# V tiles spread over the recurrence's end and the first q and k, and a new slot order in the projections

**Trace summary.** The page is one execution under the profiler, slowest core; times in us unless marked ns, Lnnn a source line. Parts: engine busy times, 40 slices in busy tenths (PEclk is TensorE's granted clock), DMA queues, the critical chain, the costliest instruction groups (busy, mean ns, idle before and its releaser), DMA issues.

```text
span 4080.2 us, 54927 instructions; the slowest of 8 cores (4042.1 to 4080.2 us)
## 1 busy us (share of the span) xinstructions
PE 3214.1 (79%) x18884; PEld 1545.3 (38%) x18884; DVE 1770.7 (43%) x2596; ACT 1565.9 (38%) x2184; POOL 1088.6 (27%) x1014
## 2 busy tenths in 40 slices
PE   3788888834978888758888737999999999999980
PEld 2333333311434444434444433444444444444430
DVE  4457767762446666643333353222222222222114
ACT  5588888871046767622333311111111111111104
POOL 1002211116046777513333211121111111111101
PEclk8799989867989999978989858999999999999995
DMA  9522332204366766663434266999999999999969
GB/s 207 127 47 46 60 51 43 43 31 101 88 108 120 130 120 125 118 165 114 171 113 161 80 110 110 170 168 170 167 168 167 171 169 170 168 167 169 169 103 319
DMA packets 352084, 530.98 MB, mean 130 GB/s; under 512 B 138820, under 2 KB 184902, under 8 KB 347462
## 3 DMA queue, kind: packets, MB, share of 16 engines
q0 software_dynamic: 199296, 336.62, 49.6%
q1 hardware_dynamic: 152520, 190.85, 18.4%
HBM read 643.21 MB, written 120.13 MB: 187 GB/s over the span
## 4 chain that ended last, share of the span: by engine, by line
PE 64%; DMA 11%; DVE 8%; ACT 6%; issue 6%; POOL 2%; another core or an unknown queue 1%; SPq 1%; POOLq 0%; DVEq 0%; ACTq 0%
PE psum L1763 11%; PE psum L1744 11%; PE psum L1749 11%; PE psum L468 6%; PE psum L980 4%; PE psum L1281 4%; PE psum L996 3%; DMA wm<-w_mod 3%; PE psum L1293 2%; DMA sgn<-sg_s 2%; PE psum L480 2%; PE psum L1053 2%; DMA out<-yo 2%; PE psum L1313 2%; DMA rpf<-rpbg 2%
## 5 line engine op out<-in xcount | busy, mean ns | idle before, releaser
L1763 PE MATMUL psum<-WD,HT 128*128 128x512 bf16 x2048 | 483.6, 392 | 66.1 <-DMA WD<-w_exp_down 59.6
L1744 PE MATMUL psum<-XT,WG 128*128 128x512 bf16 x2048 | 485.3, 380 | 20.7 <-DVE XT L1791 20.7
L1749 PE MATMUL psum<-XT,WU 128*128 128x512 bf16 x2048 | 484.8, 380 | 0.0
L1806 DVE TENSOR_TENSOR HT<-psum,SG 128x512 bf16<-128x512 f32 x256 | 177.0, 691 | 660.0 <-PE psum L1749 660.0
L1782 ACT ACTIVATE SG<-psum 128x512 f32<-128x512 f32 x256 | 152.9, 597 | 789.2 <-PE psum L1744 789.2
L980 PE MATMUL psum<-xnT,wq 128*128 128x512 bf16 (+1 forms) x1088 | 289.0, 394 | 76.6 <-DMA wq<-w_in 76.6
L1763 PEld LDWEIGHTS psum<-WD,HT 128*128 128x128 bf16 x2048 | 199.9, 100 | 297.9 <-issue 97.4
L1749 PEld LDWEIGHTS psum<-XT,WU 128*128 128x128 bf16 x2048 | 200.6, 98 | 242.8 <-issue 1.9
L1744 PEld LDWEIGHTS psum<-XT,WG 128*128 128x128 bf16 x2048 | 196.1, 98 | 252.3 <-issue 24.8
L1813 DVE SCALAR_TENSOR_TENSOR YE<-psum,gsl,g2b 128x512 f32<-128x512 f32 x128 | 96.0, 750 | 437.0 <-PE psum L1763 437.0
L468 PE MATMUL psum<-xnT,wl 128*128 128x512 bf16 (+1 forms) x1088 | 245.0, 389 | 32.5 <-ACT XIN L521 22.0
(11 more groups left out here) (196 smaller groups left out, 5273.8 us busy)
## 6 DMA issues: line engine op xcount, KB each, us to landing
WG<-w_exp_gate POOLq DMA_DIRECT2D x32, 2048.0 KB, 41.0
WU<-w_exp_up POOLq DMA_DIRECT2D x32, 2048.0 KB, 60.5
WD<-w_exp_down POOLq DMA_DIRECT2D x32, 2048.0 KB, 48.3
VT<-vall_s SPq DMA_DIRECT2D x128, 129.0 KB, 5.8
xin<-x SPq DMA_DIRECT2D x32, 512.0 KB, 8.1
sg_s<-SGT SPq DMA_DIRECT2D x64, 256.0 KB, 2.6
CS<-cos_t SPq DMA_DIRECT2D x64, 256.0 KB, 3.0
CS<-sin_t SPq DMA_DIRECT2D x64, 256.0 KB, 4.1
```

What stands on the lines that cost most here:

```text
L1744: ins = e.matmul(banks[2 + u % 2][:, :], lhsT=wgv[:, k, fc * 128:(fc + 1) * 128], rhs=xtv[:, k, :], start=(k == 0), stop=(k == 7))
L1749: ins = e.matmul(banks[4 + u % 2][:, :], lhsT=wuv[:, k, fc * 128:(fc + 1) * 128], rhs=xtv[:, k, :], start=(k == 0), stop=(k == 7))
L1763: ins = e.matmul(banks[6 + hf][:, :], lhsT=HTv[:, f, s_ * 128:(s_ + 1) * 128], rhs=wdv[:, f % 8, hf * 512:(hf + 1) * 512], start=(f == 0), ...
L1806: e.tensor_tensor(out=HTv[:, f, :], in0=banks[4 + u % 2][:, :], in1=SG[u % 2], op=ALU.mult).then_inc(d_h, 1)
```

**Starting point.**

| | before |
|---|---|
| time, median of 3 runs | 4255.52 us (4093.03 to 4297.48) |
| the profiled execution's own time | 4082.07 us |
| its span, slowest core | 4080.2 us |
| TensorE matmul busy | 3214.1 us (79%) |
| VectorE / ScalarE / GpSimd busy | 43% / 38% / 27% |
| granted TensorE clock, mean of that core | 0.892 |
| last scans and their tail | 888 to 946 us |
| first q and k, then V | 946 to 1135 us |
| attention units | 1135 to 1788 us |
| projections | 1788 to 2386 us |

**Computes.**

```python
xn = modulate(rms_norm(x), sh1, sc1)                 # per core: 4096 latent + 256 context tokens, 1024 wide
yg, xr, q, k, v, gr, gn = split_in(xn @ w_in + b_in) # 7 x 1024 columns
# branch 1: conv, then a gated linear recurrence in both directions
y_rnn = h_lat * gelu(yg)
# branch 2: neighbourhood attention, 16 heads of 64, with rotary embedding and context keys
q4, k4 = axial_rope(q), axial_rope(k)
y_na = neighbourhood_attention(q4, k4, v4, kc4, vc4, na_rpb)
# projections
mix = sigmoid(gr) * (y_rnn @ w_proj_rnn) + sigmoid(gn) * (y_na @ w_proj_na)
x = x + g1 * (mix @ w_out)
xn2 = modulate(rms_norm(x), sh2, sc2)
aff = softmax(xn2 @ w_router)                        # 16 experts
x = x + g2 * expert_choice_moe(xn2, ...)             # 16 experts, 512 tokens each
return rms_norm(x) * final_norm
```

**Patch.** V's work is split. WV now lies where XC was, and GpSimd loads it in the recurrence's last group once the products with XC are done; the q/k weights of the first pair are loaded ahead of it. V's tiles 0 to 19 are computed behind the recurrence's last gate matmuls: VectorE evicts 8 of them between the two scans, 8 between the products that give GY, and 4 after. Tiles 20 to 67 are spread over the 17 tiles of the first pair's q and k, two or three behind each. The memory map of the attention stage is rearranged for it. In the projections, z waits for yr and yn alone, and the gates sgr and sgn have a semaphore of their own, for VectorE; TensorE's slot becomes z, turn, z, out, logits, with logits seven slots back in place of eight; VectorE's becomes mix, norm, turn, affinity, mix, resid; GpSimd's and ScalarE's orders follow. `load_wq`, `store_v`, `v_proj` and `v_evac` move out of the attention stage's functions. Much of the memory map is left out below.

```diff
@@ -408,6 +412,10 @@
                 w.wait_ge(a_lt, LT["m", 2 * i + 1] + 1)
                 e.dma_start(out=sg_d[u // 8, t:t + 2, :, u % 8, :].rearrange("t p c -> p t c"),
                             in_=SGT[i % NSG].rearrange("p (t c) -> p t c", t=2)).then_inc(s_sg[i % NSG], 16)
+            w.wait_ge(d_conv, 8)
+            e.dma_start(out=bvb, in_=binv_d).then_inc(s_bv, 16)
+            for j in range(NV2):
+                store_v(e, w, j)
             for i in range(NSG):
                 w.wait_ge(s_sg[i], 16 * 16)
 
...
+                if j == 7:
+                    w.wait_ge(p_lt, LT["g", 7, 7] + 1)
+                    load_wq(e, w, 0)
+                    w.wait_ge(d_conv, 8)
+                    for i in range(4):
+                        e.memset(VS[i], 1.0).then_inc(q_one, 1)
+                    w.wait_ge(a_xcb, 8)
+                    w.wait_ge(d_ix, 16)
+                    e.dma_start(out=WVv, in_=win_v[:, :, 4 * D:5 * D]).then_inc(s_wv, 16)
...
@@ -506,6 +523,8 @@
                 gates(j, 1, 0)
                 if j < 7:
                     block_gates(j + 1)
+            for j in range(NV2):
+                v_proj(e, w, j)
...
@@ -645,13 +664,23 @@
                 scan(j, 0)
                 if j < 7:
                     conv(j + 1)
+                else:
+                    for v in range(8):
+                        v_evac(e, w, v)
                 scan(j, 1)
                 w.wait_ge(a_lt, LT["g", j, 7] + 1)
                 for c in range(4):
+                    if j == 7:
+                        v_evac(e, w, 8 + 2 * c)
+                        v_evac(e, w, 9 + 2 * c)
                     c0, c1 = NCTX + 1024 * c, NCTX + 1024 * (c + 1)
                     w.wait_ge(q_h, 4 * j + c + 1)
                     gy = GY[j % 2][:, 1024 * c:1024 * (c + 1)]
                     e.tensor_tensor(out=gy, in0=IB[1][:, c0:c1], in1=gy, op=ALU.mult).then_inc(d_yb, 1)
+            for v in range(16, NV2):
+                v_evac(e, w, v)
...
+        mem.off = m_xin2
+        bvb = mem.sb("bvb", 1024)
+        VS = [mem.sb("VS%d" % i, 516, BF16) for i in range(4)]
+        assert mem.off <= m_xin2 + 8704
+        mem.off = m_xc
         WV = mem.sb("WV", 8 * 1024, BF16)
...
+        NV2 = 20
...
@@ -816,6 +845,53 @@
                 else:
                     w.wait_ge(d_yn, n + 1)
 
+        def v_bank(j):
+
+            return (len(LT) + j) % NB if j < NV2 else j % 4
+
+        def v_jobs(X):
+
+            return range(NV2 + X * (68 - NV2) // 17, NV2 + (X + 1) * (68 - NV2) // 17)
+
+        def load_wq(e, w, hp):
+            wv_ = wq[hp % 2].rearrange("p (k n) -> p k n", k=8)
+            w.wait_ge(p_qk, 17 * (hp - 1))
+            for i_, base in enumerate((2 * D, 3 * D)):
+                e.dma_start(out=wv_[:, :, i_ * 128:(i_ + 1) * 128],
+                            in_=win_v[:, :, base + hp * 128:base + (hp + 1) * 128]).then_inc(s_wq[hp % 2], 16)
+
+        def store_v(e, w, j):
+            half, ti = divmod(j, 34)
+            w.wait_ge(d_vp, j + 1)
+            e.dma_start(out=vall_d[ti * 128:(ti + 1) * 128, half * 516:(half + 1) * 516], in_=VS[j % 4]).then_inc(s_vst[j % 4], 16)
+
+        def v_proj(e, w, j):
+            half, ti = divmod(j, 34)
+            w.wait_ge(s_wv, 16)
+            if j < NV2:
+                w.wait_ge(a_lt, min(len(LT) + j - NB + 1, len(LT)))
+                w.wait_ge(d_vp, j - NB + 1)
+            elif j < NV2 + 4:
+                w.wait_ge(d_vp, NV2)
+            else:
+                w.wait_ge(d_vp, j - 3)
+            for k in range(8):
+                ins = e.matmul(banks[v_bank(j)], lhsT=xnTv[:, k, ti * 128:(ti + 1) * 128], rhs=WVv[:, k, half * 512:(half + 1) * 512],
+                               start=(k == 0), stop=(k == 7))
+            ins.then_inc(p_vp, 1)
+
+        def v_evac(e, w, j):
+            half = j // 34
+            w.wait_ge(s_bv, 16)
+            w.wait_ge(q_one, 4)
+            w.wait_ge(p_vp, j + 1)
+            w.wait_ge(s_vst[j % 4], 16 * (j // 4))
+            vsv = VS[j % 4].rearrange("p (n c) -> p n c", n=4)
+            pvv = banks[v_bank(j)].rearrange("p (n h c) -> p n h c", n=4, h=2)
+            bvv = bvb[:, half * 512:(half + 1) * 512].rearrange("p (n h c) -> p n h c", n=4, h=2)
+            e.tensor_tensor(out=vsv[:, :, 0:64], in0=pvv[:, :, 0, :], in1=bvv[:, :, 0, :], op=ALU.add)
+            e.tensor_tensor(out=vsv[:, :, 65:129], in0=pvv[:, :, 1, :], in1=bvv[:, :, 1, :], op=ALU.add).then_inc(d_vp, 1)
+
...
-            e.dma_start(out=bvb, in_=binv_d).then_inc(s_bv, 16)
-            for k in range(2, 8):
-                load_cs(k)
-                if k > 2:
-                    load_rpf(k - 2)
...
-            for j in range(68):
-                store_v(j)
-                if j == 40:
+            for X in range(17):
+                if X % 2 == 0 and 4 <= X < 16:
+                    load_cs(X // 2)
+                if X % 3 == 0 and X:
+                    load_rpf(X // 3)
+                for j in v_jobs(X):
+                    store_v(e, w, j)
+                if X == 7:
                     for i in range(4):
                         w.wait_ge(s_vst[i], 16 * (9 if i < 2 else 8))
                     load_vc(0)
                     load_v(0)
+                    load_v(1)
...
-            load_v(1)
...
-            load_wq(0)
-            e.dma_start(out=WVv, in_=win_v[:, :, 4 * D:5 * D]).then_inc(s_wv, 16)
-            for i in range(4):
-                e.memset(VS[i], 1.0).then_inc(q_one, 1)
...
@@ -1067,9 +1116,9 @@
                 qk_half(X, 1)
                 if X >= 2:
                     rot(X - 2)
+                for j in v_jobs(X):
+                    v_proj(e, w, j)
             rot(15)
-            for j in range(68):
-                v_proj(j)
...
@@ -1196,10 +1233,12 @@
                 out = YN.rearrange("p (r c) -> p r c", c=64)[:, 32 * half:32 * half + 32, 16 * cb:16 * cb + 16]
                 e.tensor_copy(out=out, in_=banks[7].bitcast(BF16)[:, 0:512].rearrange("p (r c) -> p r c", c=16)).then_inc(d_yn, 1)
 
-            for n in range(16):
-                sin(n)
-            for j in range(68):
-                v_evac(j)
+            for X in range(17):
+                if X >= 2:
+                    sin(X - 2)
+                for j in v_jobs(X):
+                    v_evac(e, w, j)
+            sin(15)
...
+        s_sgb, SGB0 = s_vc, 64
...
@@ -1254,8 +1295,10 @@
                 sl = tb % 2
                 w.wait_ge(p_z, 16 * (tb - 1))
                 w.wait_ge(d_z, 16 * (tb - 1))
-                for buf, src in ((yr[sl], yrT_d), (yn[sl], ynT_d), (sgr[sl], sg_d[0]), (sgn[sl], sg_d[1])):
+                for buf, src in ((yr[sl], yrT_d), (yn[sl], ynT_d)):
                     e.dma_start(out=buf.rearrange("p (k t) -> p k t", k=8), in_=src[tb]).then_inc(s_blk[sl], 16)
+                for buf, src in ((sgr[sl], sg_d[0]), (sgn[sl], sg_d[1])):
+                    e.dma_start(out=buf.rearrange("p (k t) -> p k t", k=8), in_=src[tb]).then_inc(s_sgb[sl], 16)
...
-                w.wait_ge(s_blk[sl], 64 * (tb // 2 + 1))
+                w.wait_ge(s_blk[sl], 32 * (tb // 2 + 1))
...
@@ -1317,19 +1360,19 @@
                 tb, p = divmod(s, 4)
                 if tb < 8:
                     z(tb, 2 * p)
-                if b_at(s, 8) is not None:
-                    logits(b_at(s, 8))
+                if b_at(s, 7) is not None:
+                    turn(b_at(s, 7))
                 if tb < 8:
                     z(tb, 2 * p + 1)
                 if b_at(s, 4) is not None:
                     out(b_at(s, 4))
                 if b_at(s, 7) is not None:
-                    turn(b_at(s, 7))
+                    logits(b_at(s, 7))
 
         def dve_proj(e, w):
             def mix(tb, c):
                 sl = tb % 2
-                w.wait_ge(s_blk[sl], 64 * (tb // 2 + 1))
+                w.wait_ge(s_sgb[sl], SGB0 + 32 * (tb // 2 + 1))
...
@@ -1371,12 +1414,15 @@
 
             for s in range(NSLOT + 1):
                 tb, p = divmod(s, 4)
+                if tb < 8:
+                    mix(tb, 2 * p)
                 if b_at(s, 5) is not None:
                     norm(b_at(s, 5))
+                if b_at(s, 7) is not None:
+                    turn(b_at(s, 7))
                 if b_at(s, 8) is not None:
-                    turn(b_at(s, 8))
+                    affinity(b_at(s, 8))
                 if tb < 8:
-                    mix(tb, 2 * p)
                     mix(tb, 2 * p + 1)
                 if s < 4:
                     w.wait_ge(s_w3[2], 16)
@@ -1385,22 +1431,24 @@
                         e.tensor_tensor(out=Wov[:, k, :], in0=Wov[:, k, :], in1=modb3[:, 0:1024], op=ALU.mult).then_inc(d_wo, 1)
                 if b_at(s, 4) is not None:
                     resid(b_at(s, 4))
-                if b_at(s, 9) is not None:
-                    affinity(b_at(s, 9))
...
 
         def pool_proj(e, w):
+            def mix(tb, c):
```

(62 more changed lines are left out.)

**Predicted.** TensorE was taken to set the pace where the change acts, losing time in gaps. About -50 us up to V's end and -60 us in the projections, called about -105 from 4082.07, gave 3977 us; predicted 3980, range 3935 to 4150 us.

**Outcome.** Faster: a run takes 3.9% less time than it did.

The changed kernel took 3929.43 us (median of 4 runs, 3916.11 to 4047.91), before 4174.28 us (median of 4, 4077.48 to 4297.48). The ratio to before is 0.9608, with a 95% interval of 0.9545 to 0.967: faster by 3.9%. Runs in which the cores of one die were granted a lower clock than the others are left out of every ratio, so that a ratio says more than a median over all runs. The profiled execution took 3930.13 us; its span is 3928.6 us, where before had 4080.2 us.

What follows compares the result with a forecast made beforehand.

Steps and rivals of the forecast that it cites:

- two parts, 50 and 60 us: Up to V's end, -18 -44 +13, about -50 us; in the projections -60 us; together given as about -105 us.
- the price of the V tiles: At the recurrence's end: VectorE's evictions, eight ahead of the last reverse scan, eight between GY products, charged at 13 us.
- the projections' matmul time: Projections: no gain in the sum; only the slower case changed the 336.80 us of matmuls, by 96 us more.
- The early load of the q/k weights removes most of a 19 us fetch: Before the first pair's q and k: the early wq load removes 18 us of the 19 us fetch.
- Twenty V tiles move under the scans and take 35 us off: Last scans, TensorE idle: twenty V tiles, 35 us, run there, as WV can start near 871 us.
- The remaining 48 tiles fill the bubbles of q and k: 126 us together: First pair's q, k and V: 48 tiles (84 us) fill the bubbles; about 126 us in place of 170.
- The projections give 60 us, from the waits: Projections: reordering removes most of the 65.9 us xqT wait, the split wait about half of 43.1 us; -60 us taken.
- Some comes back where VectorE waits for the gates: Projections: part of the waits removed returns as VectorE waiting for the gates; no separate size, within the -60 us.
- The strongest way to end slower, the clock falling to 0.7 in denser projections: Projections: clock 0.7 in place of 0.9 adds 96 us of matmuls, ending near 4125 us; chance of slower 0.04.

**Why the kernel came out faster than forecast.**

The forecast was 3980 us, 3935 to 4150, with a chance of 0.73 for faster by over 2%. The direction is right; the median of 3929.43 us lies 5.6 us below the range. Forecast were 105 us less; the profiled executions differ by 152 us, and the ratio of 0.9608 stands for some 160 us. (Its two parts, 50 and 60 us, add up to 110 us and not to 105.) The two terms that missed, the price of the V tiles and the projections' matmul time, both erred to the same side.

**The main cause** of the measured gain is that TensorE, which sets the pace of both stages, stands idle less, and that it is granted a higher clock for it. Three fifths of it come from the projections (585.6 to 486.6 us, median of the cores), the rest from V (64.5 us up to V's end). In the projections both halves can be read on core 7, where all 2304 matmuls are in both traces (stretch, TensorE's busy time, then weight loads, VectorE, ScalarE and GpSimd; granted clock, DMA share, GB/s; before, then after):

```profile
1782.60:2381.70 599.10, 488.78 (x2304) 266.18 (x2304) 217.84 (x361) 178.98 (x282) 193.62 (x160) 0.86 0.38 127
```

```profile
1723.60:2217.00 493.40, 442.36 (x2304) 247.89 (x2304) 270.60 (x360) 182.10 (x282) 194.49 (x160) 0.93 0.45 154
```

Of the 105.7 us gained there, 46.4 us are time in which TensorE is busy with the same matmuls, at a clock of 0.93 in place of 0.86, and 59.3 us are idle time. On the other three cores with all records in both traces the busy part is 39.7 to 46.1 us.

Point by point:

- *The early load of the q/k weights removes most of a 19 us fetch.* Right, a little less: with the load put back to the stage's start alone, 12.6 us passed between the stage's start and the first matmul (16.5 us before); with it early 0.3 to 0.4 us. So some 16 us were saved, where 18 were forecast.
- *Twenty V tiles move under the scans and take 35 us off.* Right to the digit: with all tiles between q and k instead, that stretch took 152.3 us in place of 117.0.
- *They cost 13 us at the recurrence's end.* This step failed in its size: some 2 us. From the end of the last reverse scan to the attention stage's first load 21.2 to 21.5 us passed before and 22.9 to 25.9 us (median 23.6) with the tiles; with the tiles taken out from under the scans, 21.1 to 21.2 us. The 13 us are about what VectorE needs for the sixteen evictions ahead of the last products (16 x 0.75 = 12 us), as if it had no idle time there. The trace of before shows that it had, 14.71 us ahead of the product that the reverse scan starts from:

```profile
909.74 4.69 DVE L629 TENSOR_TENSOR I<-I,XR 128x4352 f32<-128x4352 f32 x1 [14.71 <-ACT XR L567]
```

  In the changed kernel the first eight evictions (895 to 905 us) fell into that time, and the product started at 909.52 us. Luck had a part in it: WV's transfer was taken from the trace of before, 28.2 us, where the q/k weights and constants moved beside it; with little beside it, it took 16.1 us. Had it taken 28.2 us from its issue at 871.43 us, the eighth tile would have been ready at about 913.5 us (an estimate, with 1.73 us a tile), some 4 us behind that start.
- *The remaining 48 tiles fill the bubbles of q and k: 126 us together.* 117.0 us. The mechanism is right, the term too large by 9 us: beside 84 us for the tiles it left 42 us to q and k, whose matmuls were busy for 37.67 us in a stretch of 51 us at a clock of 0.90. At 1.73 us a tile of eight, 17 q/k tiles (the first one half) and 48 of V with 16 rotary products of 0.22 us give 115 us.
- *The projections give 60 us, from the waits.* This is the step that failed most: 99 us. In the waits themselves it was near, in part by luck, since a wait that was not in the sum came back (the next point): on the slowest core those for the copy of the transposed tile, for a block and for the router's exponential went from 116.6 to 61.8 us, 55 us less. What the sum left out is the matmuls' own time: they took 486 us before and 440 us after, for the same work (42 of 2304 records are missing from the later trace of this core, but the cores with all of them say the same, as above), and the clock in the stage's middle rose from 0.90 to 0.98. Separately shown: with the new slot order alone, z still waiting for the gates, the same 2304 matmuls took 482.3 us in place of 516.0 and the waits 79.7 in place of 107.4. And with eight useless matmuls put into 24 of the gaps of the old order, the useful ones fell from 516.0 to 491.2 us at a clock of 0.90 in place of 0.86, though 45 us of work had come in and the stage did not grow with it (587.8 to 578.0 us, median of the cores); on none of the eight cores did the useful matmuls take as long as on the best core without the filling (477.6 to 491.8 us against 506.5 to 522.8).
- *Some comes back where VectorE waits for the gates.* VectorE does wait for them, 66.2 us, but behind products that TensorE has already made, and TensorE has no wait for VectorE's gate products. What came back is another wait: TensorE stands 38.4 us for the exponential of the logits (7.6 us before). In the new order that exponential stands on ScalarE behind the sum of squares and the square root of the tile whose out product TensorE has just made, and behind a table load of 1.28 us. It was not in the sum.
- *The strongest way to end slower, the clock falling to 0.7 in denser projections.* The opposite came: the clock of the stage's middle went from 0.90 to 0.98.

"TensorE: Matmul & The Clock Gate" of the Trainium skill, Part 1, says that the throttled state is the default and that activity releases it. The traces agree: 0.50 (1.2 GHz, the lower of the two levels) in the empty stretch under the scans, a mean of 0.81 with 20 tiles in it.

Of the two edits to the projections, the order of the slots alone gave 67.6 us, the separate wait for the gates alone 13.0 us, both 101.2 us, all against the kernel with V's changes alone; the remaining 20 us are what each is worth more once the other is there. With the order alone TensorE's wait for a block's transfers had grown from 37.6 to 50.3 us, so the separate wait had more to take.

What stays open: with the new order alone, some 11 of the 33.7 us of matmul time are more than the clock explains, most of them in the logits; and the whole times of the runs without tiles under the scans and with the late weights do not separate from the changed kernel's, so those two prices rest on the stages of one profiled execution each, on eight cores.

**What to carry to other kernels.**

Where TensorE's waits recur every few microseconds, count a removed wait more than once: list the busy time of the same matmuls at both clock levels beside the wait, since here the order alone took 27.7 us of waits and 33.7 us of matmul time. Take a transfer's duration from the surroundings that it will have, not from those that it had (28.2 us in company, 16.1 with little beside it). And work placed where its engine waits for another costs little (some 2 us for twenty evictions here): look for what ends that engine's idle time before charging it.

**What the runs showed of the hardware that was not expected.**

Two operations of VectorE that read SBUF alone got slower where the new slot order puts them beside GpSimd's additions. The norm's product took 1.284 us on every tile before and 2.251 us (median) after; the small scaling of affT, the exponentials of the router, went from a mean of 0.28 to 1.29 us. The timeline of the changed kernel shows how:

```profile
1993.08 1.26 POOL L1440 TENSOR_TENSOR MX<-M,M 128x512 bf16<-128x512 f32 x1 [7.45 <-DVE M L1381]
1993.17 2.25 DVE L1400 SCALAR_TENSOR_TENSOR xq<-x,stA,modb 128x1024 f32<-128x1024 f32 x1 [0.17 <-DVE stA L1396]
...
1995.56 2.35 POOL L1449 TENSOR_TENSOR xq<-xq,modb 128x1024 f32<-128x1024 f32 x1 [1.23 <-DVE xq L1400]
...
1996.20 1.75 DVE L1412 TENSOR_SCALAR affT<-affT,stB 128x16 f32<-128x16 f32 x1
```

The product of 1993.17 overlaps GpSimd's addition that ends at 1994.34, and itself ends at 1995.42, 1.08 us later; the affT scaling started at 1996.20, while GpSimd added until 1997.91, and ended at 1997.95. The section "Who interferes with whom" of "SBUF — State Buffer" in the Trainium skill says that a VectorE operation with two SBUF inputs, or in a two-port mode, and a GpSimd operation that reads SBUF block each other for a whole instruction. The trace agrees for the two-input product, as far as GpSimd's times can be trusted: it ends 1.08 us after GpSimd's addition, where it takes 1.284 us by itself. The scaling behaves as the page has it for a two-port mode; that it is in one, no run here shows. VectorE's busy time between 1711 and 2194 us on core 0 is 274 us, against 217 us before in the same stage. What that costs is open: neither operation stands in the chain of work that ended last, but in some slots the gate products queued right behind the scaling do (1.28 us at 1997.86), ahead of the addition to x that ScalarE's sum of squares waits for.
